# Recurrent layers in pipelined chunks of 128 channels, with the residual outside SBUF and two products on GpSimd

**Profiler page.** One profiled execution on the slowest core, in us unless ns is written; L12 is line 12 of the kernel. 1 busy time (PEld: TensorE's weight loads), 2 busy tenths in 40 slices (PEclk: granted clock), 3 DMA queues, 4 the chain that ended last, 5 costly groups with the idle time before them and its releaser, 6 DMA issues.

```text
span 4439.8 us, 49440 instructions; the slowest of 8 cores (4433.6 to 4439.8 us)
## 1 busy us (share of the span) xinstructions
PE 3392.0 (76%) x16534; PEld 1467.8 (33%) x16832; DVE 2115.1 (48%) x3162; ACT 1908.5 (43%) x2589; POOL 197.2 (4%) x256
## 2 busy tenths in 40 slices
PE   0453554899989964799999998899984554459998
PEld 0111111344434421244443333344431111114443
DVE  0465565444444115544456666544454665554445
ACT  0657556411241134511157777511157557751115
POOL 1000000000000000000010100000000000000000
PEclk9676777999999986899999999999996767679999
DMA  9210011344310020244434444144420110012222
GB/s 194 28 19 10 10 19 29 48 72 72 57 20 1 1 38 0 37 71 74 68 47 78 84 87 81 29 76 77 67 29 0 19 19 10 10 30 39 39 39 77
DMA packets 201815, 200.40 MB, mean 45 GB/s; under 512 B 34400, under 2 KB 170720, under 8 KB 200544
## 3 DMA queue, kind: packets, MB, share of 16 engines
q0 software_dynamic: 174016, 163.07, 24.9%
q1 hardware_dynamic: 27552, 34.13, 2.3%
HBM read 334.94 MB, written 25.30 MB: 81 GB/s over the span
## 4 chain that ended last, share of the span: by engine, by line
PE 62%; ACT 17%; DVE 9%; issue 8%; DMA 2%; DVEq 0%; ACTq 0%; another core or an unknown queue 0%; POOL 0%; POOLq 0%; SPq 0%
PE ps L728 19%; PE ps L710 18%; PE ps L525 5%; ACT L769 4%; ACT scr L851 3%; PE ps L492 3%; PE ps L631 3%; DVE scr L1073 3%; PE ps L653 2%; DMA wr<-w_mod 2%; ACT scr L856 1%; ACT h L807 1%; ACT scr L787 1%; PE ps L462 1%; ACT scr L858 1%
## 5 line engine op out<-in xcount | busy, mean ns | idle before, releaser
L710 PE MATMUL ps<-h,wr 128*128 128x512 bf16 x4005 | 897.0, 381 | 43.4 <-ACT scr L982 38.2
L728 PE MATMUL ps<-scr,wr 128*128 128x512 bf16 x4004 | 900.8, 379 | 4.9
L982 ACT ACTIVATE scr<-ps 128x512 f32<-128x512 f32 x512 | 304.2, 595 | 1204.4 <-PE ps L710 1197.4
L1291 DVE TENSOR_TENSOR scr<-scr 128x512 bf16<-128x512 f32 x512 | 354.1, 692 | 566.5 <-ACT scr L982 566.5
L1301 DVE SCALAR_TENSOR_TENSOR xT<-ps,mod,xT 128x512 f32<-128x512 f32 x512 | 384.0, 750 | 458.5 <-PE ps L728 456.9
L710 PEld LDWEIGHTS ps<-h,wr 128*128 128x128 bf16 x4096 | 397.6, 98 | 530.0 <-issue 63.7
L728 PEld LDWEIGHTS ps<-scr,wr 128*128 128x128 bf16 x4096 | 399.2, 98 | 479.2
L475 PE MATMUL ps<-scr,wr 128*128 128x512 bf16 x504 | 192.4, 542 | 346.0 <-ACT scr L830 144.7
L769 ACT ACT_TABLE_LOAD x222 | 284.8, 1283 | 143.7 <-DMA smalls_sb<-smalls 39.0
L787 ACT ACTIVATE scr<-xT 128x512 bf16<-128x512 f32 x288 | 174.3, 620 | 283.4 <-DVEq L397 97.5
L964 ACT ACTIVATE scr<-ps 128x1024 bf16<-128x1024 f32 (+3 forms) x256 | 218.4, 854 | 118.3 <-DVE ps L1259 67.0
(11 more groups left out here) (117 smaller groups left out, 3151.9 us busy)
## 6 DMA issues: line engine op xcount, KB each, us to landing
wr<-w_ff POOLq DMA_DIRECT2D x64, 1024.0 KB, 8.6
wr<-w_mod POOLq DMA_DIRECT2D x48, 1024.0 KB, 14.6
xT<-xin SPq DMA_DIRECT2D x8, 1024.0 KB, 19.6
wr<-lru_w_in POOLq DMA_DIRECT2D x16, 512.0 KB, 7.7
scr<-fbias POOLq DMA_DIRECT2D x16, 512.0 KB, 5.7
k_out<-wr SPq DMA_DIRECT2D x32, 256.0 KB, 2.3
v_out<-wr SPq DMA_DIRECT2D x32, 256.0 KB, 4.3
y_out<-scr SPq DMA_DIRECT2D x32, 256.0 KB, 2.7
```

What stands on the lines that cost most here:

```text
L710: mm = pe.matmul(ps[:, (v - 1) % 3, :], w1[:, k, (c % 4) * 128:(c % 4 + 1) * 128], h[:, k, tb * TB:(tb + 1) * TB], start=(k == 0), stop=(k ...
L728: mm = pe.matmul(ps[:, 3 + (v - 1) % 3, :], w2[:, k % 4, oc * 128:(oc + 1) * 128], hid[:, k, tb * TB:(tb + 1) * TB], start=(k == 0), stop= ...
L982: act.activation(out=rl[(v - 1) % 2], in_=ps[:, (v - 1) % 3, :], func=AF.Relu).then_inc(s_relu, 1)
L1291: dve.tensor_tensor(out=hid[:, c, tb * TB:(tb + 1) * TB], in0=r, in1=r, op=ALU.mult).then_inc(s_hid, 1)
```

**Starting point.**

| quantity | value |
|---|---|
| time, median of 2 runs | 4735.59 us (4567.06 to 4904.12) |
| profiled execution | 4441.4 us, span 4439.8 us |
| cores | 4433.6 to 4439.8 us, granted TensorE clock 0.885 to 0.887 |
| busy: PE, DVE, ACT, GpSimd | 3392.0, 2115.1, 1908.5, 197.2 us |

**Reference program.**

```python
def _modulate(x, shift, scale):
    return _rmsnorm(x) * (1 + scale) + shift
...
def _lru_direction(xf, w_a, b_a, w_x, b_x, lam, h0):
    r = jax.nn.sigmoid(_block_diag(xf, w_a, b_a))
    ig = jax.nn.sigmoid(_block_diag(xf, w_x, b_x))
    log_a = -LRU_C * r * jax.nn.softplus(-lam.astype(F32))
    a = jnp.exp(log_a)
    bx = jnp.sqrt(-jnp.expm1(2.0 * log_a)) * (ig * xf)
    return _linear_scan(a, bx, h0.astype(F32))

def _lru_mixer(h, w_in, conv_w, conv_b, w_a, b_a, w_x, b_x, lam, w_out, h0):
    gate_br, rec = jnp.split(h @ w_in, 2, axis=-1)
    xf = _dwconv_centred(rec, conv_w, conv_b).astype(F32)
    hs_f = _lru_direction(xf, w_a[0], b_a[0], w_x[0], b_x[0], lam[0], h0[:, 0])
    hs_b = jnp.flip(_lru_direction(jnp.flip(xf, 1), w_a[1], b_a[1], w_x[1], b_x[1], lam[1], h0[:, 1]), 1)
    final = jnp.stack([hs_f[:, -1], hs_b[:, 0]], axis=1)
    y = (hs_f + hs_b).astype(h.dtype) * jax.nn.gelu(gate_br, approximate=True)
    return y @ w_out, final
...
def _trunk(x, cond, is_ctx, lru_h0, ctx_k, ctx_v, P):
    for i in range(DEPTH):                       # 4 layers: recurrent, convolution, attention, recurrent
        sh1, sc1, g1, sh2, sc2, g2 = _adaln(cond, P['w_mod'][i], P['b_mod'][i])
        h = _modulate(x, sh1, sc1)
        y = mixer(h)                             # _lru_mixer in layers 0 and 3
        x = x + g1 * y
        h = _modulate(x, sh2, sc2)
        x = x + g2 * _sq_relu_mlp(h, P['w_ff1'][i], P['w_ff2'][i])
    return _rmsnorm(x, P['final_g']), lru_states, ks, vs
```

**Modification.** Each recurrent layer now runs in eight chunks of 128 channels, and the work of neighbouring chunks overlaps. TensorE makes a chunk's recurrent input two chunks ahead, between the gate products of the current one, in pairs of PSUM banks; the first tap of the convolution is done by ScalarE as it empties the banks, and the other taps by VectorE, which reads PSUM. Sigmoid is written as a tanh from the table that also holds the exponential, so a chunk has three table loads; ScalarE works on 1024 elements from PSUM and 2048 in SBUF. The backward direction is no longer written reversed: the scan reads and writes backwards. The three A, three B and two C buffers of 2048 f32 lie in `xT`, because the residual is put away for the mixer: layer 0 reads it again from the input, and layer 3 stores it to a scratch tensor `xd` in device memory and reads it back. GpSimd adds the directions and multiplies by the gate branch, at fixed places between its weight loads. The output projection runs once over all 1024 channels after the last chunk, with 32 residual updates in place of 128, and the norm that follows rides along with it. The barriers of the recurrent layers are gone. In layer 0 only 4 of 12 modulation tiles come before the first norm; the other 8 are loaded and used in chunks 0 to 3.

```diff
-    tiles = [('mod', 0, cg) for cg in range(12)]
+    tiles = [('mod', 0, cg) for cg in range(4)]
...
+            j = l // 3
+            tiles += [('lrec', j, 0), ('lgx', j, 0), ('lgx', j, 1)]
+            if l == 0:
+                tiles += [('mod', 0, cg) for cg in range(4, 8)]
+            tiles += [('lrec', j, 1)]
+            if l == 0:
+                tiles += [('mod', 0, 8), ('mod', 0, 9)]
+            tiles += [('lgx', j, 2)]
+            if l == 0:
+                tiles += [('mod', 0, 10), ('mod', 0, 11)]
+            tiles += [('lgx', j, 3), ('lout', j, 0), ('lout', j, 1)]
...
+        yb = scr[:, 0:8192].bitcast(BF16).rearrange("p (c n) -> p c n", c=8)
+        ymod = [scr[:, 4096 + 2048 * i:6144 + 2048 * i].bitcast(BF16) for i in range(2)]
+        xf = [scr[:, 13312:15360], scr[:, 15360:17408], scr[:, 8192:10240]]
+        Gl = scr[:, 10240:12288]
+        xfb = [scr[:, 17408:18432].bitcast(BF16), wr[3][:, 0:2048], scr[:, 12288:13312].bitcast(BF16),
+               wr[3][:, 2048:4096]]
+        Al = [xT[:, i, :] for i in range(3)]
+        Bl = [xT[:, 3 + i, :] for i in range(3)]
+        Cl = [xT[:, 6 + i, :] for i in range(2)]
+        hx = h[:].rearrange("p c n -> p (c n)").bitcast(F32).rearrange("p (c n) -> p c n", c=8)
...
+            def gate(l, k, e):
+                j, n, co = l // 3, k // 2, k % 2
+                kk = 8 * j + k
+                E = 10 * kk + e
+                wt = wtile(('lgx', j, n))
+                w.wait_ge(*tile_ready(TILE_AT['lgx', j, n]))
+                wg = wt[:, 0:2048].rearrange("p (k n) -> p k n", k=8)
+                wax = wt[:, 2048:4096].rearrange("p (k m n) -> p k m n", k=2, m=4)
+                if k == 0 and e < 2:
+                    w.wait_ge(s_conv, 6 * (kk + 1) + 6)
                 else:
-                    w.wait_ge(s_lres, run * 32 + pos - 56 + 1)
-                return ps[:, pos % 8, :]
-
-            def lru(l, j):
-                for n in range(4):
-                    run = j * 4 + n
-                    win = wtile(('lin', j, n))[:, 0:4096].rearrange("p (k n) -> p k n", k=8)
-                    wax = wtile(('lax', j, n))[:, 0:2048].rearrange("p (k m n) -> p k m n", k=2, m=4)
-                    wout = wtile(('lout', j, n))[:, 0:2048].rearrange("p (k n) -> p k n", k=2)
-                    w.wait_ge(*tile_ready(TILE_AT['lin', j, n]))
-                    for cc in range(2):
-                        for tb in range(NTB):
-                            bank = lru_bank(run, cc * 4 + tb)
-                            for k in range(NCH):
-                                mm = pe.matmul(bank, win[:, k, 256 + cc * 128:256 + (cc + 1) * 128],
-                                               h[:, k, tb * TB:(tb + 1) * TB], start=(k == 0), stop=(k == NCH - 1))
-                            mm.then_inc(s_lmm, 1)
-                    w.wait_ge(*tile_ready(TILE_AT['lax', j, n]))
-                    for co in range(2):
-                        pos = 8 + 20 * co
-                        for d in range(2):
-                            for hs in range(2):
-                                for g in range(2):
-                                    for tb in lru_tbs(d, hs):
-                                        bank = lru_bank(run, pos)
-                                        for k in range(2):
-                                            w.wait_ge(s_xfb, run * 2 + k + 1)
-                                            mm = pe.matmul(bank, wax[:, k, 2 * d + g, co * 128:(co + 1) * 128],
-                                                           xfb[:, k, tb * TB:(tb + 1) * TB], start=(k == 0), stop=(k == 1))
-                                        mm.then_inc(s_lmm, 1)
-                                        pos += 1
-                        for tb in range(NTB):
-                            bank = lru_bank(run, pos)
-                            for k in range(NCH):
-                                mm = pe.matmul(bank, win[:, k, co * 128:(co + 1) * 128],
-                                               h[:, k, tb * TB:(tb + 1) * TB], start=(k == 0), stop=(k == NCH - 1))
-                            mm.then_inc(s_lmm, 1)
-                            pos += 1
-                    w.wait_ge(*tile_ready(TILE_AT['lout', j, n]))
-                    for tb in range(NTB):
-                        for oc in range(NCH):
-                            bank = lru_bank(run, pos)
-                            for k in range(2):
-                                w.wait_ge(s_ly, (run * 2 + k) * 2 + 2)
-                                mm = pe.matmul(bank, wout[:, k, oc * 128:(oc + 1) * 128],
-                                               yb[:, k, tb * TB:(tb + 1) * TB], start=(k == 0), stop=(k == 1))
-                            mm.then_inc(s_lmm, 1)
-                            pos += 1
+                    w.wait_ge(s_iev, E - 1)
+                b = 4 + 2 * (E % 2)
+                for t in range(2):
+                    tb = 2 * (e % 2) + t
+                    if e < 8:
+                        w.wait_ge(s_xfb, 8 * j + (k | 1) + 1)
+                        for kc in range(2):
+                            mm = pe.matmul(ps[:, b + t, :], wax[:, kc, e // 2, co * 128:(co + 1) * 128],
+                                           xfb[(kk - co + kc) % 4][:, tb * TB:(tb + 1) * TB],
+                                           start=(kc == 0), stop=(kc == 1))
+                    else:
+                        for kc in range(NCH):
+                            mm = pe.matmul(ps[:, b + t, :], wg[:, kc, co * 128:(co + 1) * 128],
+                                           h[:, kc, tb * TB:(tb + 1) * TB], start=(kc == 0), stop=(kc == NCH - 1))
+                mm.then_inc(s_imm, 1)
...
+            def lru(l):
+                j = l // 3
+                for tb in range(NTB):
+                    rec(l, 0, tb)
+                    if tb < 3:
+                        stat(2 * l, 29 + tb)
+                    rec(l, 1, tb)
+                for k in range(NCH):
+                    for e in range(8):
+                        gate(l, k, e)
+                        if e < 4 and k + 2 < NCH:
+                            rec(l, k + 2, e)
+                    if l == 0 and k < 4:
+                        mod_extra(k)
+                    gate(l, k, 8)
+                    gate(l, k, 9)
+                w.wait_ge(s_ly, 8 * j + 8)
+                for tb in range(NTB):
+                    for oc in range(NCH):
+                        q = tb * NCH + oc
+                        wo = wtile(('lout', j, oc // 4))[:, 0:4096].rearrange("p (k n) -> p k n", k=8)
+                        w.wait_ge(*tile_ready(TILE_AT['lout', j, oc // 4]))
+                        if q >= 3:
+                            w.wait_ge(s_lres, 32 * j + q - 2)
+                        for k in range(NCH):
+                            mm = pe.matmul(ps[:, 3 + q % 3, :], wo[:, k, (oc % 4) * 128:(oc % 4 + 1) * 128],
+                                           yb[:, k, tb * TB:(tb + 1) * TB], start=(k == 0), stop=(k == NCH - 1))
+                        mm.then_inc(s_lo, 1)
+                        if q >= LAG:
+                            stat(2 * l + 1, q - LAG)
...
+            def tanh(l, k, e):
+                kk = 8 * (l // 3) + k
+                E = 10 * kk + e
+                d, g, half = e // 4, (e // 2) % 2, e % 2
+                u = 2 * kk + d
+                buf = (Bl if g else Al)[u % 3]
+                if u >= 3:
+                    if g == 0:
+                        w.wait_ge(s_scan, u - 2)
+                    else:
+                        w.wait_ge(s_sum if (u - 3) % 2 else s_ly, (u - 3) // 2 + 1)
+                if k == 0:
+                    w.wait_ge(s_tmp, 64 * l + 32)
+                    if l:
+                        w.wait_ge(s_xst, 16 * 32)
+                w.wait_ge(s_imm, E + 1)
+                b = 4 + 2 * (E % 2)
+                hi = 64 * g + (l // 3) * 16 + d * 8 + k
+                act.activation(out=buf[:, half * 1024:(half + 1) * 1024],
+                               in_=ps[:, b:b + 2, :].rearrange("p a n -> p (a n)"), func=AF.Tanh,
+                               bias=hb[:, hi:hi + 1], scale=0.5).then_inc(s_iev, 1)
...
+            def decay(l, k, d):
+                kk = 8 * (l // 3) + k
+                u = 2 * kk + d
+                idx = ((l // 3) * 2 + d) * 8 + k
+                w.wait_ge(s_iev, 10 * kk + 4 * d + 2)
+                if u >= 2:
+                    w.wait_ge(s_bc, 2 * (u - 2) + 2)
+                act.activation(out=Cl[u % 2], in_=Al[u % 3], func=AF.Exp, bias=cch[:, 1, idx:idx + 1],
+                               scale=cch[:, 1, idx:idx + 1]).then_inc(s_lexp, 1)
+                act.activation(out=Al[u % 3], in_=Al[u % 3], func=AF.Exp, bias=cch[:, 0, idx:idx + 1],
+                               scale=cch[:, 0, idx:idx + 1]).then_inc(s_lexp, 1)
+            def lru(l):
+                j = l // 3
+                for q in range(32, 32 + BEHIND):
```

(225 more changed lines are left out.)

340 lines of the change are left out of this document (140 added, 200 removed).

**Estimate beforehand.** It took ScalarE to set the pace: 410 us against 670 per recurrent layer, 520 less for both, and 65 less at the head; 4441 - 520 - 65 = 3856, lowered to 3840 us, range 3720 to 3980.

**After the run.** The edit saved 11.2% of the run time.

With the change the kernel takes 3950.45 to 3951.68 us, against 4438.85 to 4441.40 us before, in the executions in which both dies keep their clock, while the medians on record, 4155.32 us of 11 against 4520.69 us of 10, also hold executions in which a die ran at a lower clock. The ratio of the former is 0.888, 95% interval 0.881 to 0.896. The profiled execution took 3951.68 us. It lies in the predicted range of 3720 to 3980 us, and the median of 4155.32 us lies above it.

The account below looks back on a forecast made before the run.

Parts of the forecast that it names:

- 20 us to fill the pipeline: At the start of each recurrent layer's mixer, before chunks run steadily: 20 us of the 410 forecast per layer.
- That no engine was full and ScalarE would set the pace: Layer 3's mixer: PE 43, DVE 50, ACT 83 us busy of 100 before; afterwards ScalarE sets 38 to 40 us per chunk.
- What a table load costs: On ScalarE in each recurrent chunk: three table loads of 1.28 us, 3.8 us of its 33 us of work.
- GpSimd at 9 us per chunk, beside the path: The two product passes of each chunk on GpSimd: twice DVE's 2.285 us each, 9 us, with no term in the sum.
- strongest way to no gain: GpSimd, behind waiting weight loads, finishes a product late; the next backward gate waits, chunks take 75 us, time about 4430.
- 65 us from the head: Start of the kernel: with four modulation tiles first, the head is about 65 us shorter.
- The tail: End of each recurrent layer: 20 us for the last scans and products, 60 for the output projection with its norm.
- its step from the sum, 3856, down to 3840: Whole kernel: ACT passes under twice 1.13 us were to pull the summed 3856 us a little lower, to 3840.

**Why the prediction was right in its direction and 111 us off in its size.**

The main cause of the gain is that ScalarE's serial loop in the two recurrent layers became shorter, by two separate parts of similar size. The recurrent input and convolution are now made two chunks ahead, inside the gates of another chunk: undone alone this costs 169 us (4092.9 against 3924.3, both with two GpSimd products issued earlier). And ScalarE has 25 table loads per layer for 105: with 80 put back per layer the kernel took 4078.7 us against 3950.1, 129 us more. Undone together they cost 294 us, so they add. Apart, neither cost is a clean share of the gain, as ScalarE's waits for GpSimd's products move with them: of the 169 us 36 are longer waits of this kind, and of the 205 us of added loads some fill them. With both undone no such wait is left, and the kernel before had none. The earlier first norm is worth 43 us (3992.8 us with it undone). That accounts for most of the gain, and some 180 us of it were not taken apart.

The steps of the prediction that failed are terms of its sum. It forecast 3840 us, and the profiled execution took 3951. In each of the two recurrent layers it gave 20 us to fill the pipeline, which takes 48, and 60 to the output projection with its norm, which takes 77. It gave 65 us to the shorter head, which is 43. And it put GpSimd's products at nothing; they cost 55, against the same passes on VectorE. Step by step:

- **That no engine was full and ScalarE would set the pace** was right. A chunk was forecast at 38 to 40 us, 33 of work and 5 of waits for TensorE, and a steady one takes 37.9 us: 30.4 of work and 7.5 of waits, which are 2.86, 1.48 and 1.48 us before the second to fourth tanh and 1.7 us in the second half. TensorE, forecast at 21 us a chunk at the full clock and 41 at half, is busy 67 us of 100 there (3200 to 3300 us), some 25 a chunk, at a mean granted clock of 0.81 of full speed. The eight chunks of layer 3 were forecast at 310 us and take 294 (3092.9 to 3386.7), where the last two, without a recurrent block, take 33 and 35.
- **What a table load costs** was taken from its row, 1.283 us, and that is what it cost. The Trainium skill, ScalarE: Activation LUTs, section "What ACT_TABLE_LOAD costs", gives about 2.66 us for a switch, with a drain of 1.38 behind the load. The traces don't agree: in the kernel with 80 loads put back, two loads and the following tanh start at 3303.20, 3304.48 and 3305.78 us, 1.28 and 1.30 apart, and the measurement decides.
- **20 us to fill the pipeline** was the term most undersized: 48 us go from the end of layer 2's MLP to the first gate (3045 to 3093 us), and as long in layer 0 (92 to 140 us). The chain there was not summed. It is, in the chain of waits of the kernel after (start, duration, what), the last norm passes, which hold TensorE's first blocks until 3068, and behind them six convolution passes of 2.3 us, in series on VectorE, with no chunk under way to hide them, and a cast:

```profile
3068.52 5.64 PE ps L470 x16
3074.25 1.21 ACT scr L877
3075.55 2.34 DVE scr L1183
...
3088.27 2.33 DVE scr L1183
3090.83 1.92 ACT wr L887
3092.89 1.86 PE ps L493 x4
```

- **GpSimd at 9 us per chunk, beside the path**, had the right price and the wrong place. Alone its passes take 4.5 us each, which agrees with the 4.5 us that the Trainium skill, GPSIMD Engine Reference, section 3.1, gives for such an add. But the next chunk's backward gate needs the buffer that the product reads, and ScalarE waited 58 us for it over both layers. The prediction named this very wait as its strongest way to no gain, but gave it no share in the sum. It has two parts. Products stood behind weight loads that wait for TensorE: issuing two of the eight per layer ahead of those loads gave 3924.3 us, 26 less. And in the last chunks, where no recurrent block slows TensorE, the loop of gate, exponentials, scan and two GpSimd passes sets the period, 35 us from one add to the next (3330.87, 3365.97 and 3400.89 us); here the products of chunk 6:

```profile
3365.97 4.50 POOL L1559 TENSOR_TENSOR xT<-xT 128x2048 f32<-128x2048 f32 x1 [23.05 <-DVE stt L1224]
3370.67 6.30 POOL L1562 TENSOR_TENSOR scr<-xT,scr 128x2048 bf16<-128x2048 f32 x1 [0.20 <-POOL xT L1559]
```

  With both passes on VectorE, in a gap of 4.6 us that it has in a steady chunk, the kernel took 3895.4 us. So this part of the change lost 55 us of what the others brought. The chunks took less than their 310 us even so: the loss lies inside a term that was too long, and that the chunks came out no longer than forecast is luck.
- **65 us from the head** was 43. The fourth modulation tile is used at 52 us, but the transfer of the residual, which shares the time with the weight loads, then holds the norm until 87 us. Before the change the norm started at 117 us and waited for no transfer, so its rows did not show this.
- **The tail** was near in one part and short in the other. The last scans and products, forecast at 20, take 24 (3386.7 to 3410.6). The output projection, forecast at 60 with its norm, takes 63 to the MLP's first matmul (3410.6 to 3473.8), and the norm holds that MLP for a while yet: up to 3488 us, which answers to the 3980 us where the prediction set the layer's end before the change, it is 77 us. The MLP's first 256 matmuls take 66 us, for 55 at full clock. The store and reload of the residual hide but for some 3 us of wait in layer 3.

Layer 3 by these pieces is 48 + 294 + 24 + 77 = 443 us, where the prediction had 410. Of the 111 us, 16 are its step from the sum, 3856, down to 3840, 22 are the head, 33 are layer 3, and the other 40 are layer 0, where ScalarE also waited 18.8 us for the first product. No term of the sum stands for the 204 us between the profiled execution and the median on record, 4155 us, which lies above the range.

The rest is open. From 4439.8 us before to 3924.3 with the two products issued earlier it is 516 us, of which the two parts account for 294, and the head for 43 or somewhat more. About 180 remain, some 90 per layer, and no run took them apart. An estimate from the traces of layer 3: before the change its four output projections took 18 us each while ScalarE waited, and the norm alone another 36 (3921.4 to 3957.6), 109 in all; one projection with the norm beside it takes 63, which is 46 less. Of ScalarE's 127 us less of busy time 103 are table loads, and 24 the other passes, which take whole instead of half sequences. That leaves some 20 us per layer. The granted clock of layer 3 rose too, from 0.72 to 0.81 in the mean, and what that is worth is not shown.

**What to carry to other kernels.**

Work given to an idle slow engine is free only if nobody waits for its result or its buffer: follow the buffer's next writer, and look for a gap of the right length on the fast engine first. An engine whose queue also carries loads that wait for others makes the compute instructions behind them wait too: here that cost 26 us. Sum the fill of a pipeline along its chain as carefully as the steady step; here it was the worst term, 48 us for 20. And when one part of a change is undone, look at which waits grow or shrink: a cost can hide behind a wait that another part brought in.

**What was not expected of the hardware.**

A GpSimd pass of 4.5 us took 6.3 to 6.7 us when a VectorE pass with two inputs in SBUF had started just before it or together with it, and VectorE's pass kept its 2.29 us. When GpSimd's had started first, it kept its 4.5 us and VectorE's pass ended 2.1 to 2.2 us after it: five times in the two layers, and 6.67 us long where GpSimd was ahead by 0.04 us. Two pairs from the timelines of VectorE and GpSimd in layer 3 of the kernel after, first by VectorE's pass, then by GpSimd's:

```profile
3182.29 6.67 DVE L1194 SCALAR_TENSOR_TENSOR xT<-xT,scr 128x2048 f32<-128x2048 f32 x1 [4.92 <-ACT xT L908]
...
3330.67 2.29 DVE L1194 SCALAR_TENSOR_TENSOR xT<-xT,scr 128x2048 f32<-128x2048 f32 x1
```

```profile
3182.25 4.56 POOL L1562 TENSOR_TENSOR scr<-xT,scr 128x2048 bf16<-128x2048 f32 x1 [0.20 <-ACT xT L908]
...
3330.87 6.46 POOL L1559 TENSOR_TENSOR xT<-xT 128x2048 f32<-128x2048 f32 x1 [23.92 <-DVE stt L1224]
```

With the products on VectorE all 32 of its passes of this kind take 2.28 to 2.29 us.

The Trainium skill, SBUF — State Buffer, section "Who interferes with whom", says that such a VectorE instruction contends with a GpSimd instruction that reads SBUF, and that the issue order decides who blocks; this case agrees on both.
